# Even and odd 64-feature heads taken by turns in one TensorE visit

### What does this kernel compute?

```python
# first block: 8 index heads of 64 features score the keys
qih = qi.reshape(b, s, IDX_HEADS, IDX_DIM)      # IDX_HEADS = 8, IDX_DIM = 64
...
# second block, first mixer branch: 8 heads of 64 features
sc = jnp.einsum('bcqhd,bckhd->bhcqk', qc, kb).astype(jnp.float32) * (d ** -0.5)
sc = sc + bias[:, None].astype(jnp.float32)
...
p = jax.nn.softmax(sc, axis=-1).astype(v.dtype)
o = jnp.einsum('bhcqk,bckhd->bcqhd', p, vb)
...
# second block, second branch: 4 heads with two score maps of 64 features each
sc = jnp.einsum('bqhrd,bkhrd->bhrqk', qblk, k).astype(jnp.float32) * scale
...
attn = p[:, :, 0] - lam * p[:, :, 1]
return jnp.einsum('bhqk,bkhe->bqhe', attn.astype(v.dtype), v)
```

### Which lines change?

Score tiles of both parities are done in one visit, an even head and an odd head by turns, into the two score banks. The value products of two tiles are done in one visit likewise, the even head into partitions 0 to 63 of the output bank and the odd head into 64 to 127. For that, two tiles are transposed in one visit, into two banks, and the split of the outputs covers both parities at once. `MIX2` names only the even tile of each pair.

```diff
-for _e, _work in {6: dict(S=(6, 7)), 7: dict(S=(8,), T=(6,)), 8: dict(S=(9,), T=(7,), O=(6,)),
-                  9: dict(S=(10,), T=(8,), O=(7,)), 10: dict(S=(11,), T=(9,), O=(8,)), 11: dict(T=(10,), O=(9,)),
-                  12: dict(S=(12, 13), T=(11,), O=(10,)), 13: dict(S=(14,), O=(11,)), 14: dict(S=(15,), T=(12,)),
-                  15: dict(S=(16,), O=(12,)), 16: dict(S=(17,), T=(13,)), 17: dict(O=(13,)),
-                  18: dict(T=(14,)), 19: dict(O=(14,))}.items():
+for _e, _work in {6: dict(S=6), 8: dict(S=8, T=6), 9: dict(O=6), 10: dict(S=10, T=8), 11: dict(O=8), 12: dict(S=12, T=10),
+                  13: dict(O=10), 14: dict(S=14, T=12), 15: dict(O=12), 16: dict(S=16, T=13), 17: dict(O=13),
+                  18: dict(T=14), 19: dict(O=14)}.items():
...
+            def scores_by_turns(n, query, key):
+
+                i, heads = HEAD_GROUPS[n % 6]
+                w = P * (i + 1)
+                score_free(n)
+                score_free(n + 1)
+                for m, h in enumerate(heads):
+                    even = mm(score_bank[0][:, m * w:(m + 1) * w], query(h)[:, i * P:i * P + P], key(h)[:, 0:w],
+                              start=True, stop=True)
+                    odd = mm(score_bank[1][:, m * w:(m + 1) * w], query(h + 1)[:, i * P:i * P + P], key(h + 1)[:, 0:w],
+                             start=True, stop=True)
+                even.then_inc(s_done, 1)
+                odd.then_inc(s_done, 1)
...
             def dots(n):
-                scores(n, lambda h: half(qidx, h), lambda h: kidx[64 * (h % 2):64 * (h % 2) + 64, :])
+                scores_by_turns(n, lambda h: half(qidx, h), lambda h: kidx[64 * (h % 2):64 * (h % 2) + 64, :])
...
-                    scores(6 + a, lambda h: half(page, h), lambda h: half(page[:, 4:8, :], h))
+                    scores_by_turns(6 + a, lambda h: half(page, h), lambda h: half(page[:, 4:8, :], h))
...
                 for n, h in enumerate(heads):
                     for kt in range(i + 1):
+                        b = n * (i + 1) + kt
                         if t < 12:
-                            v = va[:, kt * 512 + h * 64:kt * 512 + h * 64 + 64]
+
+                            for odd in range(2):
+                                c = kt * 512 + (h + odd) * 64
+                                ins = mm(o_bank[64 * odd:64 * odd + 64, n * P:(n + 1) * P], va[:, c:c + 64],
+                                         turned[:, odd, b * P:(b + 1) * P], start=(kt == 0), stop=(kt == i))
...
-                ins.then_inc(o_done, 1)
+                ins.then_inc(o_done, 2 if t < 12 else 1)
...
             dots(0)
-            dots(1)
             tokens(4)
             qk_stat(0)
             dots(2)
-            dots(3)
             pair(5)
             head_spread(0, root[:, :])
             dots(4)
-            dots(5)
```

More of the change, by code:

```diff
@@ L130, with tiles_turned, outputs_split @@
 MIX2 = [{} for _ in range(20)]
-for _e, _work in {6: dict(S=(6, 7)), 7: dict(S=(8,), T=(6,)), 8: dict(S=(9,), T=(7,), O=(6,)),
-                  9: dict(S=(10,), T=(8,), O=(7,)), 10: dict(S=(11,), T=(9,), O=(8,)), 11: dict(T=(10,), O=(9,)),
-                  12: dict(S=(12, 13), T=(11,), O=(10,)), 13: dict(S=(14,), O=(11,)), 14: dict(S=(15,), T=(12,)),
-                  15: dict(S=(16,), O=(12,)), 16: dict(S=(17,), T=(13,)), 17: dict(O=(13,)),
-                  18: dict(T=(14,)), 19: dict(O=(14,))}.items():
+for _e, _work in {6: dict(S=6), 8: dict(S=8, T=6), 9: dict(O=6), 10: dict(S=10, T=8), 11: dict(O=8), 12: dict(S=12, T=10),
+                  13: dict(O=10), 14: dict(S=14, T=12), 15: dict(O=12), 16: dict(S=16, T=13), 17: dict(O=13),
+                  18: dict(T=14), 19: dict(O=14)}.items():
     MIX2[_e] = _work
+def tiles_turned(t):
+    return (t, t + 1) if t < 12 else (t,)
+def outputs_split(t):
+    return t + 1 if t < 6 else 7 + (t - 6) // 2 if t < 12 else 10 + t - 12
 CONSTS = 4
@@ L474, in o_view @@
                 i, heads = HEAD_GROUPS[t % 6]
+                part = slice(0, P)
                 if t < 6:
-                    part, tiles = slice(0, P), slice(16 + heads[0], 16 + heads[-1] + 1, 2)
+                    tiles = slice(16 + heads[0], 16 + heads[-1] + 1, 2)
                 else:
-                    part, tiles = slice(64 * (t % 2), 64 * (t % 2) + 64), slice(heads[0] // 2, heads[-1] // 2 + 1)
+                    tiles = slice(heads[0] // 2, heads[-1] // 2 + 1)
             else:
@@ L484, in o_view, with turn_banks @@
             return part, tiles, slice(i * P, i * P + P), src
+        def turn_banks(t):
+            return stat_bank if 6 <= t < 12 and t % 2 else turn_bank
         @block.scalar
@@ L611, in copy_turned @@
                     act.wait_ge(o_done, t - 1)
-                act.activation(by_half(turned[:, t % 2, :]), backwards(turn_bank[:, :]), ACT.Copy).then_inc(pt_done, 1)
+                act.activation(by_half(turned[:, t % 2, :]), backwards(turn_banks(t)[:, :]), ACT.Copy).then_inc(pt_done, 1)
             def o_high(t):
@@ L616, in o_high @@
                 if t < 12:
-                    act.wait_ge(o_done, t + 1)
+                    act.wait_ge(o_done, t + 1 if t < 6 else t + 2)
                 else:
@@ L921, in _ @@
                                    scale=0.5).then_inc(read_a, 1)
[L922 to L935, removed]
+                if "T" in MIX2[e]:
+                    for t in tiles_turned(MIX2[e]["T"]):
+                        copy_turned(t)
+                t = MIX2[e].get("O", 0)
+                if 6 <= t < 12:
+                    o_high(t)
+                elif t >= 12:
+                    w = P * len(DIFF_TILES[t - 12][1])
+                    act.wait_ge(s_done, 18)
+                    act.wait_ge(o_done, t + 1)
+                    act.activation(ob_raw(t, True), o_bank[:, 0:w], ACT.Square).then_inc(hsq, 1)
+                    act.activation(ob_raw(t), o_bank[:, 0:w], ACT.Copy).then_inc(ob_copied, 1)
+                if "S" in MIX2[e]:
+                    exps(MIX2[e]["S"])
+                    exps(MIX2[e]["S"] + 1)
             round_unit(U["BA"] + 2)
@@ L1300, in o_low @@
                 part, tiles, tok, src = o_view(t)
-                dve.wait_ge(oh_done, t + 1)
+                dve.wait_ge(oh_done, outputs_split(t))
                 dve.tensor_tensor(hl[part, tiles, tok], src, hh[part, tiles, tok].bitcast(F32),
@@ L1539, in _ @@
                     rest_unit(U["QA"] + e + 2)
[L1540 to L1543, removed]
+                if 6 <= MIX2[e].get("O", 0) < 12:
+                    o_low(MIX2[e]["O"])
+                if "S" in MIX2[e]:
+                    a = MIX2[e]["S"]
                     logits(a)
-                for a in MIX2[e].get("S", ()):
+                    logits(a + 1)
                     probs(a)
+                    probs(a + 1)
             rest_unit(U["BA"] + 2)
@@ L1846, in turn @@
                 if t:
-                    pe.wait_ge(pt_done, t)
+                    pe.wait_ge(pt_done, t - 1 if 6 <= t < 12 and t % 2 else t)
                 slot = t % 4 if t < 12 else (2 * (t - 12) + 1) % 4
                 for b in range(4):
-                    ins = pe.transpose(turn_bank[:, b * P:(b + 1) * P], logit[:, slot, b * P:(b + 1) * P], ident[:, :])
+                    ins = pe.transpose(turn_banks(t)[:, b * P:(b + 1) * P], logit[:, slot, b * P:(b + 1) * P], ident[:, :])
                 ins.then_inc(tr_done, 1)
@@ L1856, in values @@
                 i, heads = HEAD_GROUPS[t % 6] if t < 12 else DIFF_TILES[t - 12]
-                pe.wait_ge(pt_done, t + 1)
+                pe.wait_ge(pt_done, tiles_turned(t)[-1] + 1 if t >= 6 else t + 1)
                 if 1 <= t <= 12:
-                    pe.wait_ge(ol_done, t)
+                    pe.wait_ge(ol_done, outputs_split(t) - 1)
                 elif t > 12:
@@ L1874, in values @@
                     for kt in range(i + 1):
+                        b = n * (i + 1) + kt
                         if t < 12:
-                            v = va[:, kt * 512 + h * 64:kt * 512 + h * 64 + 64]
+                            for odd in range(2):
+                                c = kt * 512 + (h + odd) * 64
+                                ins = mm(o_bank[64 * odd:64 * odd + 64, n * P:(n + 1) * P], va[:, c:c + 64],
+                                         turned[:, odd, b * P:(b + 1) * P], start=(kt == 0), stop=(kt == i))
                         else:
                             v = vb[:, kt * 512 + h * P:kt * 512 + h * P + P]
-                        b = n * (i + 1) + kt
-                        ins = mm(o_bank[part, n * P:(n + 1) * P], v, turned[:, t % 2, b * P:(b + 1) * P],
-                                 start=(kt == 0), stop=(kt == i))
-                ins.then_inc(o_done, 1)
+                            ins = mm(o_bank[part, n * P:(n + 1) * P], v, turned[:, t % 2, b * P:(b + 1) * P],
+                                     start=(kt == 0), stop=(kt == i))
+                ins.then_inc(o_done, 2 if t < 12 else 1)
             pair(3)
```

(9 more changed lines are left out.)

### What does the profiler show before the change?

One profiled execution on the slowest core, in us unless ns is written; L12 is line 12 of the kernel. 1 busy time (PEld: TensorE's weight loads), 2 busy tenths in 40 slices (PEclk: granted clock), 3 DMA queues, 4 the chain that ended last, 5 costly groups with the idle time before them and its releaser, 6 DMA issues.

```text
span 1100.8 us, 22070 instructions
## 1 busy us (share of the span) xinstructions
PE 1083.7 (98%) x8802; PEld 1064.0 (97%) x8802; DVE 668.0 (61%) x774; ACT 556.1 (51%) x756; POOL 192.5 (17%) x234
## 2 busy tenths in 40 slices
PE   9999999999999999999999999999999999999998
PEld 7989999999999999999999999999999999999998
DVE  5588974757866655458644445665564777444343
ACT  5445698435644444366533334456565455333343
POOL 1001101123321120033412211010000224221110
PEclk8999999999999999999999999999999999999999
DMA  7734346755676636666666446754434457664463
GB/s 218 240 114 155 118 151 196 243 189 141 173 196 183 191 96 173 186 215 182 180 193 188 131 134 175 253 190 153 136 127 160 154 149 185 194 176 137 137 177 108
DMA packets 289751, 187.03 MB, mean 170 GB/s; under 512 B 6703, under 2 KB 286326, under 8 KB 289686
## 3 DMA queue, kind: packets, MB, share of 16 engines
q1 hardware_dynamic: 289566, 186.02, 57.0%
q10 hardware_dynamic: 120, 0.09, 0.0%
HBM read 184.94 MB, written 1.08 MB: 169 GB/s over the span
## 4 chain that ended last, share of the span: by engine, by line
PE 83%; DVE 6%; ACT 5%; issue 2%; POOL 1%; DMA 1%; SPq 0%; ACTq 0%; DVEq 0%
PE bank L1602 52%; PE bank L1582 8%; PE bank L1584 8%; PE bank L1583 8%; ACT wh L495 2%; DVE wl L1092 2%; DVE page_y L1118 2%; PE bank L1825 1%; PE bank L1668 1%; PE bank L1660 1%; PE bank L1662 1%; PE bank L1661 1%; POOL xl L974 1%; PE bank L1880 1%; PE bank L1630 1%
## 5 line engine op out<-in xcount | busy, mean ns | idle before, releaser
L1092 DVE TENSOR_TENSOR wl<-raw,wh 128x2048 fp32r<-128x2048 f32 (+3 forms) x211 | 403.1, 1911 | 269.7 <-ACT wh L495 269.5
L1602 PE MATMUL bank<-xh,wh 128*128 128x256 f32 x1552 | 441.9, 285 | 5.2 <-DVE page_g L1462 4.3
L495 ACT ACTIVATE wh<-raw 128x2048 fp32r<-128x2048 f32 (+3 forms) x212 | 336.3, 1588 | 215.9 <-PE bank L1602 120.0
L1602 PE MATMUL bank<-xl,wh 128*128 128x256 f32 x1584 | 442.7, 283 | 1.2 <-POOL xl L974 1.2
L1602 PE MATMUL bank<-xh,wl 128*128 128x256 f32 x1552 | 438.9, 283 | 0.0
L1602 PEld LDWEIGHTS bank<-xh,wh 128*128 128x128 f32 x1552 | 297.8, 192 | 7.1 <-DVE wl L1092 6.0
L1602 PEld LDWEIGHTS bank<-xl,wh 128*128 128x128 f32 x1584 | 301.6, 192 | 2.0 <-POOL xl L974 1.6
L1602 PEld LDWEIGHTS bank<-xh,wl 128*128 128x128 f32 x1552 | 297.8, 192 | 0.0
L1582 PE MATMUL bank<-hh,wh 128*128 128x256 f32 x768 | 218.7, 285 | 1.7 <-ACT page_y L699 1.6
L1583 PE MATMUL bank<-hl,wh 128*128 128x256 f32 x768 | 217.3, 283 | 0.0
L1584 PE MATMUL bank<-hh,wl 128*128 128x256 f32 x768 | 217.3, 283 | 0.0
(11 more groups left out here) (230 smaller groups left out, 958.1 us busy)
## 6 DMA issues: line engine op xcount, KB each, us to landing
raw<-in_ffn_w_in SPq DMA_DIRECT2D x88, 512.0 KB
raw<-in_w_in SPq DMA_DIRECT2D x24, 1024.0 KB
raw<-in_w_up SPq DMA_DIRECT2D x48, 512.0 KB
raw<-in_w_mix_in SPq DMA_DIRECT2D x20, 1024.0 KB
raw<-in_ffn_w_out SPq DMA_DIRECT2D x32, 448.0 KB
raw<-in_w_down SPq DMA_DIRECT2D x24, 512.0 KB
raw<-in_ffn_w_out SPq DMA_DIRECT2D x16, 512.0 KB
raw<-in_w_attn_br SPq DMA_DIRECT2D x4, 1024.0 KB
```

What stands on the lines that cost most here:

```text
L495: act.activation(wh[:, u % RING, 0:w], raw[:, u % RING, 0:w], ACT.Copy).then_inc(rounded, 1)
L1092: dve.tensor_tensor(wl[:, s, 0:w], raw[:, s, 0:w], wh[:, s, 0:w].bitcast(F32), ALU.subtract).then_inc(rest, 1)
L1602: ins = mm(lin[group(u) % 3][:, s * T:(s + 1) * T], w, (low if j == 1 else high)[:, t0 + k, :], start=(k == 0 and j == 0), stop=(k == K - ...
```

### How fast was the old version?

| what | value |
|---|---|
| time, median of 3 runs | 1109.63 us (1108.56 to 1110.34) |
| the profiled execution's own time | 1102.64 us |
| its span | 1100.8 us |
| TensorE products busy | 1083.7 us (98%) |
| VectorE busy | 668.0 us (61%) |
| ScalarE busy | 556.1 us (51%) |
| granted TensorE clock, mean | 0.995 |
| chain that ended last | PE 83%, DVE 6%, ACT 5%, issue 2% |

### What did the forecast say?

TensorE, 98% busy, was taken to bound the kernel; savings on score and value visits summed to 9 us with value overlap, 6.5 without, giving 1101.3 us, range 1099.0 to 1104.5.

### Did it help?

The kernel now needs 0.74% less time.

The changed kernel took 1099.53 us (median of 7 runs, 1097.31 to 1102.24) beside 1108.56 us for the kernel before (7 runs, 1103.11 to 1110.34). The ratio is 0.9926, with a 95% interval from 0.9907 to 0.9945: faster by about 8 us.

A forecast was written before the change was run, and what follows sets the result against it.

The forecast's parts named there:

- Separate score visits of the second mixer merged: Second mixer, 256-column scores: four pairs in separate visits become one visit each, saving 4 x 1.06 = 4.2 us.
- Score visits of sixteen 128-column instructions: Eight instructions per half, only partly overlapped at 1.64 us; by turns about 1.05 us, three times, saving 1.8 us.
- Value products: Six visits of about 1.0 us become three, saving 3 us if output halves overlap, chance two in three.
- Index scores: Index visits of 256 columns already overlap and gain nothing; part of the index saving may be lost in VectorE's selection.
- Paired softmaxes: VectorE and ScalarE held from preparing weights; TensorE waits some 3 us after four new pairs: 1113 us; slower 0.03.
- the case without value overlap: Value products save only the fixed part of a visit, 0.5 us in all, making the sum 6.5 us.

### Why was the prediction right, term by term?

The main cause: even and odd heads of 64 features use different halves of TensorE's array, and the change brings their instructions close enough to run two at a time. With everything merged and taken by turns, but both heads on the same half, the kernel took 1060.92 us from the first index score to its end, against 1050.02 us for the changed kernel and 1058.95 us for the one before. In the second mixer, where 8.70 of the 8.93 us were gained, it took 99.57 us, against 91.78 and 100.48: merging the visits without the overlap leaves 0.91 us of gain.

- Separate score visits of the second mixer merged (256 columns, four instructions of each parity): four pairs were said to save 4.2 us, since two such visits back to back took 1.07 us and one alone 1.06. The paired visits took 1.06 to 1.07 us; 4.2 us were saved.
- Score visits of sixteen 128-column instructions: 1.05 us each was forecast, 1.8 us in all for three. They took 1.09 us instead of 1.64, so 1.65 us. With all even instructions of a visit ahead of all odd ones again, they took 1.64 us again.
- Value products: overlap was given two chances in three, with 3 us if it came. It came: three visits of 1.02 us stand for six, 3.06 us. With only the value products and transposes paired, the second mixer was 3.05 us shorter. With both heads sent to the same output half, a value visit took 1.89 us.
- Index scores: visits of 256 columns were said to gain nothing, and took 1.07 us before and after. Part of the index gain was said to be at risk in VectorE's selection. The third index visit came 0.56 us sooner, counted from the first, but the stretch up to the second mixer's scores shrank by only 0.23. So a part was lost, but not there: behind the selection, where the second mixer's weights are waited for, the kernel was still 0.53 us ahead. There a weight transfer took 7.42 us instead of 7.12, and TensorE's wait for VectorE's low weight parts went from 0.9 to 1.2 us.
- Paired softmaxes: the fear was that two tiles' softmax at a time would hold VectorE and ScalarE from preparing weights, so that TensorE waits some 3 us after each of four new pairs. TensorE waited for nothing between 740 and 850 us, before or after.
- A term that the sum left out: two restarts of the weight products after half-array visits went as well, 0.38 us (48 products take 5.95 us after such a visit, 5.75 us otherwise).

The terms added up to 9 us with overlap; 8.93 us were measured in the trace. That they agree so closely is in part luck: the restarts that were left out (0.38 us) are about offset by the longer weight transfer (0.30 us) and by the 128-column visits (1.65 us where 1.8 was forecast). The medians went from 1108.56 to 1099.53 us, 9.03 us apart; that this is so near is luck too: start-up alone differs by several us between executions, and 25 later runs of the kernel before had a median of 1104.84 us. The forecast of 1101.3 us was high because it weighed in the case without value overlap and started from a median of 1109.63 us (three runs).

The Trainium skill, "TensorEngine Tiling (Array Packing)", section Theoretical Speedup, gives up to 2x where one dimension is at most 64. This case agrees: a value visit of sixteen instructions took 1.89 us on one half and 1.02 on two, fixed part included.

### What carries over to other kernels?

Here products that use only half of TensorE's array cost about half as much where instructions of the other half stood beside them (1.89 us on one half, 1.02 on two): look for 64-row or 64-column products in visits of one parity, and read from the trace whether two start together. Blocks of four instructions already overlapped across their border (1.07 us for eight, in either order); those of eight overlapped only in part (1.64 us against 1.09 by turns). Where start-up differs by microseconds from run to run, compare a change of less than 1% by stretches of the trace, from a landmark ahead of the change to the end.

### What did the runs show that was not expected?

Products did not start in program order, the order in which the kernel issues them. In the run that puts all even products of a visit ahead of all odd ones, with four even score products ahead of four odd ones, the first odd one started 0.01 us after the first even one (763.07 and 763.06 us), and the second even one only at 763.38; with eight ahead, the first odd one started with the fifth even one, 0.55 us after the first. The Trainium skill, "TensorE: Matmul & The Clock Gate", section The mechanism, says that products keep program order in start and end; the starts at 763 us do not, and the measurement decides.

Start-up varies: the first index score began at 41.85, 47.68, 42.04, 43.08 and 51.23 us in five executions whose programs are alike up to there. In the late execution of the changed kernel, five low-part subtractions on GpSimd took 6.95 us, in the early one of the kernel before 3.70. The latest of the five has 6.96 us there, the other two 3.70 and 3.71. In the execution of the changed kernel TensorE was busy for 2.40 us of the stretch from 17 to 22 us, and afterwards, from 22 to 29 us, its granted clock was 0.50, the lower of its two levels (1.2 GHz); in the kernel before it was busy for 4.88 us, and the clock afterwards was 1.00. These rows of busy time by stretches are from the kernel after and then before (stretch, length, then busy us and instructions of PE, weight loads, DVE, ACT and POOL, granted clock, DMA share, GB/s):

```profile
17.00:22.00 5.00, 2.40 (x14) 1.38 (x13) 4.87 (x11) 3.34 (x5) 5.00 (x3) 1.00 0.46 148
22.00:25.00 3.00, 2.60 (x9) 1.61 (x10) 0.22 (x1) 0.38 (x3) 0.84 (x2) 0.50 1.08 361
25.00:29.00 4.00, 4.00 (x12) 1.73 (x11) 2.29 (x1) 2.18 (x7) 0.00 (x0) 0.50 0.61 186
```

```profile
17.00:22.00 5.00, 4.88 (x29) 3.96 (x28) 5.00 (x10) 4.60 (x9) 3.70 (x5) 0.75 0.54 180
22.00:25.00 3.00, 3.00 (x17) 1.66 (x17) 2.96 (x6) 1.90 (x6) 0.00 (x0) 1.00 0.68 205
```

Why GpSimd was slower in two of the executions stays open.
